# State-space stage of the second block: channels in rows and tokens in columns, two heads at once on halves of the array

## The chip, the cores and the metric

The kernel runs on one core of one Trainium2 chip, as one launch. The metric is the device time of that launch in microseconds (us), lower is better. The core has five engines that run side by side and meet through semaphores: TensorE (PE in the profile; its weight loads are PEld), VectorE (DVE), ScalarE (ACT), GpSimd (POOL) and SyncE (SP), which issues DMAs.

## The reference, cut to what matters

The program is two blocks of two layers each, on 256 tokens of width 1024, everything in float32. The first block (attention, Fourier and pooling branches and a large expert layer) is not touched by the change. The second block's layer is a hybrid mixer and a memory attention. Of the mixer this is the part that matters:

```
z_c, xbc_c, dt_c = columns of h @ w_in          # z_c: the gate, 1024 columns, the last before xbc_c
xs, bm, cm = split(silu(causal_conv(xbc_c)))    # xs: 16 heads of 64 channels; bm, cm: 2 groups of 128
dt = softplus(dt_c + dt_bias);  acs = cumsum(dt * a)
y_h = (mask * exp(acs_l - acs_s) * (cm @ bm^T)) @ (xs_h * dt_h)     # one 256 x 256 causal product a head
yc  = (y + d_skip * xs) * silu(z_c)
yc  = rms_norm(yc, ssm_norm_w)                  # over all 1024 channels of a token
out = concat([ya, yb, yc]) @ w_out              # ya, yb: two attentions, each times silu of its gate
```

## The kernel before

The kernel is written as a row of stages. In each stage a function per engine is run (`run_stage`), and a stage begins when all engines have left the one before. Within a stage the order on each engine is the order in which its function writes the instructions; counted semaphores (`products`, `ready_v`, `ready_a`, `gated`, `emptied`, `filled`, ...) tie the engines together. Weights come through a ring of SBUF buffers (`ring`, `lent`), loaded by SyncE in the order of a plan and freed by the product that used them last. A float32 product `pe.matmul(...)` shows as two MATMUL records in the trace, a float32 transpose as one.

For the change three stages of a layer of the second block matter; each runs once per layer, so twice in all.

1. The attention stage (`pair_attention`, called from `second_attention`): 16 pairs of heads. Between its own products PE has a "filler": the projection of the last two blocks of 512 columns of `w_in` (`W2_LAST`, the most of the gate z_c), two k-steps per pair of heads, with tokens in rows: L1469 is a product with 128 tokens as stationary operand and 512 weight columns as moving operand. ACT takes the finished banks out at L3108.

2. A stage that turns the convolved channels into rows of tokens, `x_rows` (L1036).

3. The state-space stage (`ssm_stage`). PE forms cb = cm bm^T for two groups (L3184, L3185). Then for each head h of 16: ACT makes the decays (L3309, L3310, then the exponential L3321, into one of two buffers); DVE multiplies them with cb into `kernel_[h % 2]`, one of two buffers (L3252); PE does three products with the kernel as stationary operand and 64 channels as moving operand (L3194 to L3196), which gives tokens in rows and channels in columns. ACT may write decay h only after DVE has read decay h-2, and DVE may write kernel h only after PE has used kernel h-2. Beside the heads PE runs the generator `first_half`: four groups of four transposes of the gated attention output (L3162), taken out by ACT (L3318), and then 32 products of 512 columns with the first half of `w_out` (L3173). How many steps of it follow each head is written at L3197. DVE gates the attention rows (`gate`, L3293 and L3295), multiplies x by dt (`with_steps`) and by d_skip (`with_skip`, both L3208), and takes a group of eight heads out of PSUM in `rows_of` (L3222: add the skip; L3227: gate). PE then turns these rows (`turn_last`, L3138), ACT takes them out with the norm's gain (L3327), sums the squares of the rows (L3331), and PE multiplies with the second half of `w_out` (L3152, `second_half`). DVE adds the first half to the stream (L3235) and the second half times the inverse root (L3280). The program's next stage begins with transposes at L1080.

## Time and profile before

| what | value |
|---|---|
| median of 3 runs | 3571.42 us (3566.41 to 3573.07) |
| the profiled execution's own time | 3570.65 us |
| its span, first to last instruction | 3568.9 us |
| busy share of the span: PE, PEld, DVE, ACT, POOL | 75%, 37%, 66%, 20%, 42% |
| state-space stage of layer 0 | 3030.4 to 3110.5 us |
| state-space stage of layer 1 | 3397.9 to 3479.4 us |
| attention stage ahead of it in layer 0 | ends at about 3027 us |

Busy shares are averages over stages with different limits, so the two state-space stages have to be read by themselves. The rows come in a few forms. A row of stretches gives, for a stretch of the span, the busy time of each engine with its number of instructions, and the granted TensorE clock as a share of full speed. A row of the timeline gives a start, a busy time, the engine, the line, the tiles and sizes, and in brackets the idle time of the engine just before with what ended it. Consecutive instructions of the same kind are merged into one row ("x16").

### The profile page before, as it was taken

What the parts mean: (1) busy time and instruction counts of PE and PEld (TensorE: products, weight loads), DVE (VectorE), ACT (ScalarE), POOL (GpSimd) and SP (SyncE); (2) the same over time, 40 slices, a digit from 0 to 9 for tenths busy, and PEclk for the clock granted to TensorE, in tenths of its full rate; (3) what the DMA queues carried; (4) which work ended last, traced back from release to release, by engine and by line L of the source; (5) the groups of instructions that cost most, each with busy time, mean ns of one, the idle gap of its engine ahead of it and who ended that gap; (6) DMA issues with size and microseconds to landing.
All of it is one profiled execution on the core that took longest, in us unless ns stands there. A gap on an engine that the chain in (4) does not pass through costs nothing. (4 is left out here: it accounts for less than half of the span.)

```text
span 3568.9 us, 30576 instructions
## 1 busy us (share of the span) xinstructions
PE 2659.8 (75%) x8773; PEld 1336.0 (37%) x8773; DVE 2342.5 (66%) x5334; ACT 705.3 (20%) x1885; POOL 1484.0 (42%) x1582
## 2 busy tenths in 40 slices
PE   6998667876798666863287876098408899999998
PEld 2444633223462232211022463042102265565555
DVE  1232887988887778889855467977895546424642
ACT  1021100322123200310132220022003204311331
POOL 0000265775546665767772026667677400000000
PEclk8999878996899888986698998599759999999999
DMA  8657599999999999999998259999999753334322
GB/s 316 247 171 259 217 396 392 401 396 336 398 393 369 369 404 403 409 386 372 410 409 295 84 192 404 409 391 409 407 409 409 302 200 136 118 107 145 133 95 77
DMA packets 345649, 1086.52 MB, mean 304 GB/s; under 512 B 32656, under 2 KB 41356, under 8 KB 338188
## 3 DMA queue, kind: packets, MB, share of 16 engines
q0 software_dynamic: 227216, 849.45, 60.8%
q1 hardware_dynamic: 118268, 235.12, 18.6%
q8 instruction: 73, 1.20, 0.1%
q14 instruction: 92, 0.75, 0.1%
HBM read 1080.21 MB, written 4.24 MB: 304 GB/s over the span
## 5 line engine op out<-in xcount | busy, mean ns | idle before, releaser
L2447 ACT ACTIVATE heads<-common,dots 128x128 f32<-128x128 f32 x768 | 289.5, 398 | 627.9 <-PE psum L2463 490.5
L2503 POOL DMA_INDIRECT lent<-in_peer_u_dram,picks_u x274 | 258.2, 943 | 345.0 <-DVE picks_u L2199 173.9
L2413 DVE SCALAR_TENSOR_TENSOR lent<-lent,psum 128x1024 f32<-128x1024 f32 x274 | 326.2, 1218 | 40.8 <-DMA lent<-in_peer_u_dram,picks_u 35.9
L1214 PE MATMUL psum<-ring,turned 128*128 128x512 f32 (+1 forms) x800 | 326.2, 567 | 24.4 <-DVEq L478 6.4
L2463 PE MATMUL psum<-lent,heads 128*128 128x512 f32 x524 | 284.8, 636 | 41.9 <-DMA lent<-in_peer_v_dram,picks_u 29.1
L2463 PE MATMUL psum<-proj,heads 128*128 128x512 f32 x374 | 209.1, 652 | 137.9 <-ACT heads L2447 113.1
L2503 POOL DMA_INDIRECT lent<-in_peer_v_dram,picks_u x262 | 254.3, 971 | 104.0 <-issue 40.6
L1884 PE MATMUL psum<-ring,turned 128*128 128x512 f32 x512 | 238.3, 624 | 41.4 <-DVE mixed L1938 21.4
L2421 DVE SCALAR_TENSOR_TENSOR psum<-lent,dots,psum 128x512 f32<-128x512 f32 x262 | 197.6, 754 | 95.1 <-DMA lent<-in_peer_v_dram,picks_u 85.0
L2463 PE MATMUL psum<-turned,heads 128*128 128x512 f32 x258 | 144.3, 648 | 152.0 <-ACT heads L2447 132.5
L2413 DVE SCALAR_TENSOR_TENSOR proj<-proj,psum 128x1024 f32<-128x1024 f32 x195 | 233.5, 1219 | 31.7 <-DMA proj<-in_peer_u_dram,picks_u 25.4
L2503 POOL DMA_INDIRECT proj<-in_peer_u_dram,picks_u x195 | 183.5, 941 | 111.3 <-DVE proj L2413 79.0
L1214 PEld LDWEIGHTS psum<-ring,turned 128*128 128x128 f32 x800 | 152.8, 193 | 195.1 <-issue 175.7
L2503 POOL DMA_INDIRECT proj<-in_peer_v_dram,picks_u x187 | 176.0, 941 | 73.2 <-issue 32.5
L2503 POOL DMA_INDIRECT turned<-in_peer_u_dram,picks_u x135 | 129.7, 961 | 139.8 <-SPq L439 67.7
L2421 DVE SCALAR_TENSOR_TENSOR psum<-proj,dots,psum 128x512 f32<-128x512 f32 x186 | 140.2, 754 | 67.2 <-DMA proj<-in_peer_v_dram,picks_u 61.7
L2413 DVE SCALAR_TENSOR_TENSOR turned<-turned,psum 128x1024 f32<-128x1024 f32 x135 | 161.7, 1218 | 23.4 <-DMA turned<-in_peer_u_dram,picks_u 21.5
L2463 PEld LDWEIGHTS psum<-lent,heads 128*128 128x128 f32 x524 | 82.1, 189 | 240.5 <-DMA lent<-in_peer_v_dram,picks_u 216.0
L1884 PEld LDWEIGHTS psum<-ring,turned 128*128 128x128 f32 x512 | 101.6, 201 | 175.7 <-issue 143.5
L2463 PE MATMUL psum<-heads 128*128 128x512 f32 x130 | 74.4, 655 | 123.4 <-ACT heads L2447 115.1
L2463 PEld LDWEIGHTS psum<-proj,heads 128*128 128x128 f32 x374 | 61.0, 194 | 281.2 <-DMA proj<-in_peer_v_dram,picks_u 145.6
L2012 PE MATMUL psum<-turned,ring 128*128 128x256 f32 (+1 forms) x832 | 149.9, 334 | 4.3 <-DMA ring<-in_peer_wq_dram 3.4
(416 smaller groups left out, 4669.2 us busy)
## 6 DMA issues: line engine op xcount, KB each, us to landing
ring<-in_w_in_dram SPq DMA_DIRECT2D x37, 2048.0 KB, 9.0
ring<-in_peer_wq_dram SPq DMA_DIRECT2D x10, 2048.0 KB, 14.9
lent<-in_w_in_dram SPq DMA_DIRECT2D x9, 2048.0 KB, 8.2
ring<-in_w_out_dram SPq DMA_DIRECT2D x9, 2048.0 KB, 8.3
proj<-in_ada_w_dram POOLq DMA_DIRECT2D x14, 1024.0 KB, 6.7
heads<-in_ada_w_dram POOLq DMA_DIRECT2D x13, 1024.0 KB, 7.0
gate_rows<-in_ada_w_dram POOLq DMA_DIRECT2D x13, 1024.0 KB, 7.1
lent<-in_w_out_dram SPq DMA_DIRECT2D x5, 2048.0 KB, 8.1
```

The lines of the kernel that those rows point to most:

```text
L1214: mm = pe.matmul(psum[:, b % nb, 0:cols], lhs(k, it), w[:, kk, :], start=k == 0, stop=k == k_total - 1)
L1884: mm = pe.matmul(psum[:, 2 * ((q + i) % deep), :], turned_s[place][:, k, i * P:i * P + P], w[:, k, :], start=k == 0, stop=k == KD - 1)
L2012: mm = pe.matmul(psum[:, i % 3, 0:P * nt], w[:, k, (h % 4) * P:(h % 4) * P + P], turned_s[s][:, k, P * t0:P * (t0 + nt)], start=k == 0, st ...
L2413: dve.scalar_tensor_tensor(out=src, in0=src, scalar=1.0, in1=kept_row, op0=ALU.mult, op1=ALU.mult, accum_out=weight).then_inc(rows_used.se ...
L2421: dve.scalar_tensor_tensor(out=acc, in0=part, scalar=weight, in1=acc, op0=ALU.mult, op1=ALU.add)\
L2447: act.activation(diags[n % DIAGS], ident, ACT.Copy, scale=dots[:, j:j + 1]).then_inc(diag_ready.sem, 1)
L2463: pe.matmul(kept_row[:, 0:512], diags[n % DIAGS], row_slot(r)[:, 0:512], start=j == 0, stop=j == PICKS - 1).then_inc(pe_rows.sem, 1)
L2503: pool.indirect_dma_start(out=row_slot(r), out_offset=None, in_=tables_dram[which], in_offset=bass.IndirectOffsetOnAxis(ap=picks_u[:, t, j ...
```

## The change

The state-space stage is written the other way round, and what feeds it follows.

- **Products of a head pair.** `kernel_` becomes the moving operand and x times dt the stationary one: for a pair of heads c there are four products (`pair`): two of 64 stationary columns and 256 moving columns, one for each head, which write partitions 0 to 63 and 64 to 127 of one bank, and two of 128 moving columns for the second token tile. The result has channels in rows and tokens in columns. A pair waits for both kernels, so for `ready_v.at(2 * c + 2)`, and DVE writes kernels 2c+2 and 2c+3 only after pair c.
- **Skip.** x times d_skip is no longer added by DVE: after pairs 2, 3, 5 and 7 PE adds four products of it with the identity into the bank (`skip`).
- **Gate.** The 1024 gate columns are projected as channels in rows in the attention stage (`gate_product`: w_in as stationary operand, 256 tokens as moving operand, twice as many products of half the columns). The tokens' inverse root then lies along the columns, so DVE multiplies each of four pieces with `roots_row` (`with_root`) ahead of the tanh. The plan of loads takes the columns from 3336 on in two blocks ("gate2"), the end block starts at 3072 instead of 4096, and `roots_row` is kept at another place of `mixed`.
- **Out of PSUM.** `take_turned` gates straight out of PSUM into the layout that the `w_out` product wants, so `turn_last` and its evictions go. ACT squares each piece and multiplies it with the norm's gain (`square_and_gain`); DVE adds the four pieces of squares, and PE sums them over channels with four products with a column of ones between the two blocks of `second_half`.
- **Order.** The steps of `first_half` after each pair are `pieces = (2, 2, 4, 5, 5, 5, 5, 0)`, and DVE and ACT have their work at other heads.

```diff
-W2_FIRST, W2_REST, W2_LAST = [5], [0, 1, 2, 3, 4], [6, 7]
+W2_FIRST, W2_REST = [5], [0, 1, 2, 3, 4]
...
+        def gate_product(pe, bank, w, j, k):
+
+            for n in (2 * k, 2 * k + 1):
+                side, kk = n // KD, n % KD
+                c = 2 * j + side
+                mm = pe.matmul(bank[:, 256 * side:256 * side + 256], w[:, kk, c * P:c * P + P], second_home(l)[:, kk, :],
+                               start=kk == 0, stop=kk == KD - 1)
+            return mm
...
+        order = [(0, 0), (0, 1), (1, 0), (1, 1)]
+        pieces = (2, 2, 4, 5, 5, 5, 5, 0)
+        skips_after = {2: 0, 3: 1, 5: 2, 7: 3}
...
+        def pair(pe, c):
+
+            j = c // 2
+            pe.wait_ge(*ready_v.at(2 * c + 2))
+            if j >= 2 and c % 2 == 0:
+                pe.wait_ge(*gated.at(5 + j - 2))
+            y = psum[:, j % 2, 256 * (c % 2):256 * (c % 2) + 256]
+            for half in range(2):
+                pe.matmul(y[64 * half:64 * half + 64, :], x_dt[:, 0, c * P + 64 * half:c * P + 64 * half + 64],
+                          kernel_[half][:, 0:256], start=c % 2 == 0, stop=False)
+            for half in range(2):
+                mm = pe.matmul(y[64 * half:64 * half + 64, P:2 * P], x_dt[:, 1, c * P + 64 * half:c * P + 64 * half + 64],
+                               kernel_[half][:, 256:384], start=False, stop=False)
+            mm.then_inc(*products.one())
+
+        def skip(pe, j):
+
+            pe.wait_ge(*skipped.at(j // 2 + 1))
+            for c in (2 * j, 2 * j + 1):
+                for t in range(2):
+                    c0 = 256 * (c % 2) + t * P
+                    mm = pe.matmul(psum[:, j % 2, c0:c0 + P], x_rows[:, t, c * P:c * P + P], ident, start=False, stop=c % 2 == t == 1)
+            mm.then_inc(*products.one())
...
         def tensor(pe):
...
-            for h in range(16):
-                m = kernel_[h % 2]
-                pe.wait_ge(*ready_v.at(h + 1))
...
-                for _ in range(1 if h < 4 else 0 if h < 5 else 3 if h < 9 else 2):
+            for c in range(8):
+                pair(pe, c)
+                if c in skips_after:
+                    skip(pe, skips_after[c])
+                for _ in range(pieces[c]):
                     next(others, None)
...
+        def with_root(dve, j):
+
+            z = gates_t[:, j, :].rearrange("p (c t) -> p c t", c=2)
+            dve.tensor_tensor(out=z, in0=z, in1=roots_row.unsqueeze(1).broadcast_to([P, 2, 256]), op=ALU.mult)\
+               .then_inc(*scaled.one())
...
+        def take_turned(dve, j):
+
+            after = [c for c in skips_after if skips_after[c] == j][0]
+            dve.wait_ge(*products.at(pair_done(after) + 1))
+            dve.scalar_tensor_tensor(out=y_piece(j).rearrange("p c t -> p (c t)"), in0=silu_t[j], scalar=HALVED, in1=psum[:, j % 2, :],
+                                     op0=ALU.mult, op1=ALU.mult).then_inc(*gated.one())
...
                 if h >= 2:
-                    dve.wait_ge(*products.at(summed(h - 2)))
+                    dve.wait_ge(*products.at(pair_done(h // 2 - 1)))
...
+                if h < 4:
+                    gate_rows_of(dve, h)
+                if 1 <= h < 5:
+                    with_root(dve, h - 1)
                 if h == 4:
+                    with_skip(dve, 0)
+                elif h == 5:
                     masked(1)
...
+            def square_and_gain(j):
+                act.wait_ge(*gated.at(j + 5))
+                act.activation(squares_t[j], y_piece(j).rearrange("p c t -> p (c t)"), ACT.Square).then_inc(*squared.one())
+                act.wait_ge(*squared.at(j + 1))
+                for e in range(2):
+                    c = 2 * j + e
+                    ins = act.activation(y_t[:, 8 + c, :], y_t[:, 8 + c, :], ACT.Copy, scale=column("ssm_norm_w_2", 8 * l + c))
+                ins.then_inc(*emptied.one())
...
-            for t in range(2):
-                act.activation(squares[:, t, :], y_v[:, t, 1024:2048], ACT.Square,
-                               accum_out=stats[:, t:t + 1]).then_inc(*ready_a.one())
+                if h in (9, 11, 15):
+                    square_and_gain((9, 11, 15).index(h))
+            square_and_gain(3)
```

On PE, at the place where the head products end their first part and the `w_out` products (L3173, 128x512) begin, the order before is this: heads 3, 4 and 5, then three of the large products.

```order
L3194 MATMUL psum<-turned,heads 128x64
L3195 MATMUL psum<-turned,heads 128x64
L3196 MATMUL psum<-turned,heads 128x64
L3162 MATMUL psum<-common,mixed 128x128 x4
L3194 MATMUL psum<-turned,heads 128x64
L3195 MATMUL psum<-turned,heads 128x64
L3196 MATMUL psum<-turned,heads 128x64
L3194 MATMUL psum<-turned,heads 128x64
L3195 MATMUL psum<-turned,heads 128x64
L3196 MATMUL psum<-turned,heads 128x64
L3173 MATMUL psum<-ring,lifted 128x512 x3
```

The same place of PE in the changed kernel: pair 1, the last eight transposes (L3159), pair 2, the first skip (L3219), and the `w_out` products (L3170 there).

```order
L3206 MATMUL psum<-heads,turned 64x256 x2
L3209 MATMUL psum<-heads,turned 64x128 x2
L3159 MATMUL psum<-common,mixed 128x128 x8
L3206 MATMUL psum<-heads,turned 64x256 x2
L3209 MATMUL psum<-heads,turned 64x128 x2
L3219 MATMUL psum<-common,turned 128x128 x4
L3170 MATMUL psum<-ring,lifted 128x512 x4
```

Six heads still stand ahead of the first large product, now as three pairs, and four products of the skip have come between.

On DVE, the order before from kernel 3 (L3252) to kernel 5, which the first large product stands behind:

```order
L3252 TENSOR_TENSOR heads<-heads 128x384
L3293 SCALAR_TENSOR_TENSOR gate_rows<-gate_rows,proj 128x512
L3295 SCALAR_TENSOR_TENSOR mixed<-gate_rows,mixed 128x512
L3252 TENSOR_TENSOR heads<-heads 128x384
L3240 TENSOR_TENSOR heads<-psum,tables 128x256
L3241 TENSOR_TENSOR heads<-psum,tables 128x128
L3208 TENSOR_TENSOR turned<-turned,soft 128x2x512
L3252 TENSOR_TENSOR heads<-heads 128x384
```

The same piece of DVE in the changed kernel, from kernel 3 (L3313 there) to kernel 5; L3253 is `with_root`, L3240 is the row of `scale_rows`:

```order
L3313 TENSOR_TENSOR heads<-heads 128x384
L3261 SCALAR_TENSOR_TENSOR gate_rows<-gate_rows,proj 128x512
L3262 SCALAR_TENSOR_TENSOR mixed<-gate_rows,mixed 128x512
L3253 TENSOR_TENSOR proj<-proj,mixed 128x512
L3313 TENSOR_TENSOR heads<-heads 128x384
L3253 TENSOR_TENSOR proj<-proj,mixed 128x512
L3240 TENSOR_TENSOR turned<-turned,small_rows 128x2x512
L3313 TENSOR_TENSOR heads<-heads 128x384
```

The multiplications by the root have come in (there are four ahead of kernel 5, two of them here), the skip's scaling has moved ahead of kernel 5, and the mask of the second group and the dt scaling have moved behind it.

## Rows read from the trace of the kernel before

**Rows 1.** Stretches of both stages: us, busy (count) by engine, PEclk, DMA, GB/s.
```profile
3030.40:3044.40 14.00, 9.64 (x60) 8.73 (x61) 12.60 (x21) 14.00 (x34) 0.00 (x0) 0.88 0.01 2
3044.40:3109.80 65.40, 65.34 (x206) 33.17 (x205) 21.33 (x44) 17.80 (x47) 0.00 (x0) 0.97 0.27 96
3397.90:3412.60 14.70, 11.56 (x61) 10.73 (x61) 13.23 (x22) 14.66 (x36) 0.00 (x0) 0.70 0.00 1
3412.60:3478.70 66.10, 66.06 (x205) 33.47 (x205) 20.68 (x43) 17.17 (x45) 0.00 (x0) 0.96 0.27 96
```
**Rows 2.** Timeline of DVE in layer 1 (its first row: layer 0).
```profile
3033.30 0.56 DVE L3252 TENSOR_TENSOR heads<-heads 128x384 f32<-128x384 f32 x1 [1.00 <-ACT heads L3321]
...
3400.82 0.56 DVE L3252 TENSOR_TENSOR heads<-heads 128x384 f32<-128x384 f32 x1 [1.00 <-ACT heads L3321]
3401.30 0.69 DVE L3293 SCALAR_TENSOR_TENSOR gate_rows<-gate_rows,proj 128x512 f32<-128x512 f32 x1
3402.02 0.69 DVE L3295 SCALAR_TENSOR_TENSOR mixed<-gate_rows,mixed 128x512 f32<-128x512 f32 x1
3402.62 0.55 DVE L3252 TENSOR_TENSOR heads<-heads 128x384 f32<-128x384 f32 x1
...
3409.38 1.23 DVE L3208 TENSOR_TENSOR turned<-turned,soft 128x1024 f32<-128x1024 f32 x1
3410.64 0.56 DVE L3252 TENSOR_TENSOR heads<-heads 128x384 f32<-128x384 f32 x1
```
**Rows 3.** Timeline of PE, both layers.
```profile
3044.44 4.39 PE L3173 MATMUL psum<-ring,lifted 128*128 128x512 f32 x6
...
3412.59 5.26 PE L3173 MATMUL psum<-lent,lifted 128*128 128x512 f32 x6
...
3440.23 0.33 PE L3194 MATMUL psum<-turned,heads 128*128 128x64 f32 x2
...
3442.61 0.33 PE L3194 MATMUL psum<-turned,heads 128*128 128x64 f32 x2
...
3450.15 1.04 PE L3138 MATMUL psum<-common,mixed 128*128 128x128 f32 x8
3451.02 13.90 PE L3152 MATMUL psum<-ring,lifted 128*128 128x512 f32 x32
3464.76 13.90 PE L3152 MATMUL psum<-lent,lifted 128*128 128x512 f32 x32
```
**Rows 4.** Stretches of layer 1, the granted clock in the third last column.
```profile
3410.00:3414.00 4.00, 3.65 (x13) 2.83 (x13) 3.90 (x6) 3.94 (x11) 0.00 (x0) 0.50 0.00 0
3414.00:3418.00 4.00, 4.00 (x9) 1.66 (x7) 0.72 (x2) 1.55 (x4) 0.00 (x0) 0.56 0.00 0
3418.00:3422.00 4.00, 4.00 (x18) 2.35 (x17) 0.81 (x2) 1.32 (x3) 0.00 (x0) 1.00 0.00 0
```
**Rows 5.** Timeline of PE in the first block: a whole-array form and the form of halves.
```profile
1297.71 2.06 PE L1323 MATMUL psum<-tables,proj 128*128 128x256 f32 x8
1299.69 1.08 PE L1329 MATMUL psum<-tables,proj 128*64 128x256 f32 x8
```
**Rows 6.** Timeline of PE: whole-array products of 256 columns, and the attention's filler.
```profile
3113.89 10.60 PE L1218 MATMUL psum<-turned,ring 128*128 128x256 f32 x48 [1.03 <-DVE turned L1097]
...
3387.93 1.98 PE L1469 MATMUL psum<-ring,turned 128*128 128x512 f32 x4
```
**Rows 7.** Groups by line of the stage, layer 1: xcount | busy, mean ns | idle before.
```profile
L3227 DVE SCALAR_TENSOR_TENSOR mixed<-gate_rows,mixed 128x512 f32<-128x512 f32 x4 | 2.6, 688 | 0.1
L3301 ACT ACTIVATE gate_rows<-proj 128x512 f32<-128x512 f32 x8 | 4.9, 619 | 0.3 <-PEq L419 0.3
L3318 ACT ACTIVATE lifted<-psum 128x512 f32<-128x512 f32 x4 | 2.3, 583 | 0.0
L3321 ACT ACTIVATE heads<-heads 128x384 f32<-128x384 f32 x16 | 8.3, 519 | 0.3
L3309 ACT ACTIVATE heads<-proj,soft 128x256 f32<-128x256 f32 x12 | 6.0, 503 | 11.5 <-DVE heads L3252 11.5
```

More of the change, by code:

```diff
@@ L1462, in fill @@
             g = 0
-            for key, tiles, lhs, _ in filler:
+            for key, tiles, piece, _ in filler:
                 w = take(pe, key)
@@ new lines, in with_root, with gate_rows_of @@
+        def with_root(dve, j):
+            z = gates_t[:, j, :].rearrange("p (c t) -> p c t", c=2)
+            dve.tensor_tensor(out=z, in0=z, in1=roots_row.unsqueeze(1).broadcast_to([P, 2, 256]), op=ALU.mult)\
+               .then_inc(*scaled.one())
+        def gate_rows_of(dve, n):
+            t, i = order[n]
+            y, g, th = gate_piece(n)
+            dve.wait_ge(*step_a.at(n + 1))
+            chain(dve, step_v, dve.scalar_tensor_tensor(out=th, in0=th, scalar=1.0, in1=g, op0=ALU.add, op1=ALU.mult))
+            dve.scalar_tensor_tensor(out=y, in0=th, scalar=HALVED, in1=y, op0=ALU.mult, op1=ALU.mult).then_inc(*gated.one())
@@ new lines, in gate_piece, with gate_turned @@
+        def gate_piece(n):
+            t, i = order[n]
+            g0 = 768 if i == 0 else 2312 + 512 * i
+            return y_v[:, t, 512 * i:512 * i + 512], proj2[:, t, g0:g0 + 512], silu_gates[:, t, 512 * i:512 * i + 512]
+        def gate_turned(dve, j):
+            dve.wait_ge(*step_a.at(j + 5))
+            chain(dve, step_v, dve.scalar_tensor_tensor(out=silu_t[j], in0=silu_t[j], scalar=1.0, in1=gates_t[:, j, :],
+                                                        op0=ALU.add, op1=ALU.mult))
```

176 lines of the change are left out of this document (79 added, 97 removed).

## The prediction

> **What bounds the kernel now.** I read the stretches of the two state-space stages first, then the timeline of DVE and of PE in them, and last the granted clock.
>
> The stretches [rows 1] cut each stage in two. In the first 14.0 us (layer 0) and 14.7 us (layer 1) ACT is busy all the time and DVE 12.6 and 13.2 us, while PE's 9.6 and 11.6 us are spread out: this part is set by the ACT-DVE chain of the heads. In the rest PE is busy 65.34 of 65.40 us and 66.06 of 66.10 us, while DVE and ACT have two thirds of the time free. So the time of a stage is the time at which PE gets its first `w_out` product plus the PE work that is left then. Work taken off DVE or ACT in the second part is worth nothing; work put on them in the first part moves the whole stage.
>
> I count from T0, the start of the first kernel product on DVE: 3033.30 in layer 0 and 3400.82 in layer 1 [rows 2]. Nothing ahead of it changes. Before, the first `w_out` product starts at T0 + 11.14 (3044.44) and T0 + 11.77 (3412.59), and the last one's start of its row plus 13.90 gives the end, 3478.66 in layer 1, T0 + 77.84 [rows 3]. Layer 0 is PE-busy to 3109.74 by the same rule, T0 + 76.44 [rows 1, 2].
>
> The layers differ by the clock. In layer 1 the granted clock is 0.50, so 1.2 GHz, from 3410 on at the latest, 0.56 over the stretch to 3418, so low until about 3417.5, and full, 2.4 GHz, from 3418 on [rows 4]: the first six `w_out` records take 5.26 us there, 4.39 in layer 0 [rows 3], where full clock would be 5 x 0.427 + 0.59 = 2.72 (0.427 is 13.74 us between the two starts of L3152 over 32 records [rows 3]). So the low clock costs 2.5 us behind the first product in layer 1 and 1.7 in layer 0.
>
> **Part by part: the PE work behind the first `w_out` product.** At full clock.
>
> - The 64 products with `w_out` stay: 128 records of 0.427 = 54.6 us.
> - Heads before: ten (6 to 15). The period of two steps and a head is 3442.61 - 3440.23 = 2.38 [rows 3], less 4 x 0.427 leaves 0.67 a head, 6.7 us. Transposes before: 16 (L3138), 0.87 for eight (3451.02 - 3450.15 [rows 3]), 1.74 us. Sum before 63.1; 77.84 - 11.77 - 2.5 = 63.6, so 0.5 is unexplained, and I keep it.
> - Pairs after: five (3 to 7). The halves form exists in the trace: L1329, eight records of 256 columns in the 128*64 form, takes 1.08 us, while the same count and columns on the whole array takes 2.06 [rows 5]. So the two halves run at the same time: four steps of 0.216 (10.60 us for 48 records [rows 6]) and a tail of about 0.2. A pair is two steps of 0.216 and two of 0.108 (0.87 over 8 [rows 3]), so 0.65, plus the changes of form. From start to start L1323 takes 1299.69 - 1297.71 = 1.98, where 8 x 0.216 is 1.73: 0.25 for changing form and back. Together 0.90, for five pairs 4.5 us.
> - Skips after: three (1 to 3) of four products of 128 columns, two records each: 8 x 0.108 = 0.87, three times, 2.6 us.
> - Sum of squares: four products with one moving column. No row has one; the bounds are nothing (hidden behind the large products) and twice the 0.87 of eight 128-column records. I take 0.9.
> - Sum after: 54.6 + 4.5 + 2.6 + 0.9 + 0.5 = 63.1, against 63.6. PE saves 0.5 us per layer there and no more: what it saves in heads (2.2) and transposes (1.7) it gives back as skip and sum.
>
> The Trainium skill ("TensorEngine Tiling (Array Packing)", Key Properties) says that changing the tiling mode drains the array, which speaks against a form that is entered and left eight times a layer. The trace agrees with a small price, the 0.25 us above [rows 5]; without it the pairs' 4.5 us would be 3.3.
>
> **When the first `w_out` product can start.** It stands behind pair 2 and the first skip, so behind kernel 5. DVE's steps, start to start [rows 2]: a kernel 0.48, a gating of attention rows 0.72 + 0.60. Head 0 is thus 1.80 as before (3402.62 - 3400.82). A multiplication by the root (128x512) has no row; bounds are 0.48, the smaller kernel product, and 0.72, the chained gate; the nearest row is L3227, 0.69 busy [rows 7], and such a one shows 0.60 from start to start (3402.62 - 3402.02 [rows 2]), so 0.61. Heads 1 to 3: 2.41 each. Head 4: kernel 0.48, root 0.61, skip scaling 1.26 (3410.64 - 3409.38). Kernel 5 starts at 1.80 + 3 x 2.41 + 2.35 = T0 + 11.4, against T0 + 9.8 before, and ends at 12.0. So the four roots and the skip scaling (3.7) put 1.6 us more on this chain than the mask and dt scaling that left it.
>
> ACT must not be later. Its tanh of a gate piece now waits for the root, at heads 3 to 6, and behind it stand an eviction and the exponential: 0.62 + 0.58 + 0.52 busy [rows 7], at most 1.7 us, and DVE needs the exponential 2.4 us after that root. It fits for heads 3, 4 and 5; for head 6 the exponential ends near T0 + 13.1, about when pair 2 is done and DVE can use it. If it did not fit, up to 1 us a head.
>
> Then PE: pair 2 (0.95 with its entry) and skip 0 (0.87) end at T0 + 13.8 at full clock, and at about T0 + 15.3 at half clock. PE has less to do than before in this part (pairs of 0.9 for two heads of 0.67), and before it was not enough: the clock was low until 3417.5 [rows 4], T0 + 16.7. I take low clock until T0 + 16.7 in layer 1 and, where its cost was 0.8 us less and the first product 0.6 earlier, until T0 + 15.6 in layer 0, and so a first product at T0 + 15.3 in both.
>
> - Layer 0: 15.3 + 63.1 = T0 + 78.4, against 76.44: +2.0, and with 0.15 for what is still slow +2.1.
> - Layer 1: 15.3 + 63.1 + 0.7 (half of the 1.4 us at low clock) = T0 + 79.1, against 77.84: +1.3.
>
> **What lies beside other work.** The gate's filler in the attention stage: four records of 512 columns, 4 x 0.427 = 1.71 us, become eight of 256 at 0.216 = 1.73 [rows 3, 6]: 0.02 us for each of 16 places, 0.3 us a layer, and PE is the busy engine there; bounds 0 and 1 us a layer. Bytes and number of loads stay. ACT's evictions of it lose an operand and stay hidden. In the second part DVE loses 5.3 us (L3222, L3227) and gains four takes out of PSUM (2.8), three additions of squares (2.1); ACT loses L3327 and L3331 and gains four squares at 0.62 and eight 256-column copies at 0.50 [rows 7]: all against 63 us of PE. At the stage's end the last piece is ready for `w_out` about 0.7 (DVE) + 0.6 + 2 x 0.4 (ACT) + waits, 2.9 us, after skip 3, and PE has eight large products, 6.8 us, in front. The inverse root starts after 13.7 us of `second_half`; the next bank is due 0.9 + 6.8 us later, and the two evictions that wait for the root are 0.75-us instructions in the same 7.7 us (estimate from L3227's 0.69): hidden. The last product and its eviction stay as they are.
>
> Between two pairs PE has four or five large products, 3.4 or 4.3 us, and DVE must make two kernels with what stands between them. The tightest are pair 3 (kernel 6, dt scaling, gating, kernel 7: 0.48 + 1.26 + 0.72 + 0.56 and waits, 3.2) and pair 7 (kernel 14, two additions 1.3, squares 0.7, kernel 15: 3.1 and waits). I cost it at nothing; if the cover is gone, PE waits by the excess.
>
> **Sum.** 2.1 + 1.3 + 2 x 0.3 = +4.0 us on the profiled execution's 3570.65 (span 3568.9 and 1.7 around it), 3574.7; the median of the runs shown lies 0.8 higher, so 3575.
>
> **Rivals.**
>
> 1. *The clock is up when the large products come.* The order gives PE dense work from pair 2 on, and in layer 0 the clock was at 0.88 over the first part [rows 1]. Then the first product is at T0 + 13.8 and the end at T0 + 76.9 in both layers: +0.5 and -0.9, with the filler +0.2 in all, 3571.5. Against it: layer 1 of before had more PE work there and stayed low.
> 2. *PE waits for kernels* (slower). Both kernel buffers are now held by a pair, so DVE cannot work ahead during a pair. For it: margins of 0.2 to 1.2 us at pairs 3 and 7 out of my own additions, and ACT's head 6. It decides once DVE needs more than the 3.4 or 4.3 us that PE covers. If pairs 3 to 7 each come 1 us late: 5 x 1 x 2 = +10, 3585.
> 3. *The halves do not overlap here* (slower). Then a pair costs 0.65 more, eight a layer: 5.2 x 2 on top, 3585. Against it stands the row of L1329 with the very form [rows 5].
> 4. *It is faster.* I find no mechanism above 1 us a layer except that low clock vanishes entirely (2.5 and 1.7 us), which with rival 1 is -1 to -2 us, 3569; to be beyond 0.2% something that I do not see must leave the path.
>
> **Chances.** Forecast 0.50, rival 1 0.22, rival 2 0.13, rival 3 0.04, rival 4 0.11. 0.2% is 7.1 us, about what a measurement of this kernel can tell from no change; the forecast and rival 1 lie inside it. Rivals 2 and 3 are slower beyond it, and so is 0.04 of the forecast's own upper side. Rival 4 is beyond it for 0.08. That gives faster 0.08, same 0.71, slower 0.21. Range: from 3566 (rival 1 with the scatter of the runs, 3566.41 to 3573.07) to 3585.
>
> **What would show it.** In the changed trace: kernel 5 on DVE at T0 + 11.4; the first L3170 at T0 + 15.3 (13.8 for rival 1); L3206 records in twos at one time, a pair near 0.9 us at full clock; no idle PE with DVE as releaser between the first L3170 and the end (rival 2 would show it at L3206); the last L3186 row ending near T0 + 78.5 and 79.1. I am wrong if kernel 5 comes before T0 + 10.5 or after 12.5, if PE waits at L3206, or if the attention stage changes its length by over 1 us.

## The result, and the profile after

The changed kernel takes 3578.72 us (median of 29 runs, 3574.68 to 3584.27) against 3571.72 for the kernel before on the same chips (29 runs, 3565.12 to 3578.44). The ratio is 1.0019 (95% interval 1.0013 to 1.0025): +7.0 us, with an interval of +4.6 to +8.9. It lies inside the predicted range, 3.7 us above the predicted 3575.

The profiled execution took 3580.82 us. The head of its page and the busy times, in which nothing stands out (PE, DVE, ACT and POOL are as busy as before within 0.2% of their time and PEld 1.6% more, on a span 10.1 us longer):

```profile
span 3579.0 us, 30794 instructions
PE 2662.3 (74%) x8885; PEld 1357.5 (38%) x8885; DVE 2347.2 (66%) x5342; ACT 704.2 (20%) x1869; POOL 1483.1 (41%) x1582
```

The stretches of the two state-space stages after, cut at the first `w_out` product, answer to [rows 1]. Each pair runs from the first cb product to the first `w_out` product, and from there to the end of the last one (us, busy time and count of PE, PEld, DVE, ACT and POOL, the granted clock, DMA share, GB/s):

```profile
3035.28:3052.64 17.36, 9.64 (x56) 7.26 (x57) 15.53 (x26) 16.13 (x38) 0.00 (x0) 0.85 0.01 1
3052.64:3117.10 64.46, 64.45 (x201) 30.02 (x200) 19.87 (x42) 15.58 (x35) 0.00 (x0) 0.99 0.28 98
3406.99:3424.04 17.05, 9.06 (x56) 6.81 (x57) 15.22 (x26) 15.73 (x37) 0.00 (x0) 0.86 0.00 1
3424.04:3488.81 64.77, 64.77 (x201) 30.16 (x200) 20.18 (x42) 15.89 (x36) 0.00 (x0) 0.98 0.28 98
```

The form of the stage has stayed: a first part with PE half idle, then PE busy without a gap. The first part has grown by 3.3 and 2.4 us, and the second has shrunk by only 0.9 and 1.3.

DVE in layer 1 after, from kernel 0 (T0 = 3409.87) on, as in [rows 2]:

```profile
3409.87 0.56 DVE L3313 TENSOR_TENSOR heads<-heads 128x384 f32<-128x384 f32 x1 [1.00 <-ACT heads L3395]
...
3413.47 0.68 DVE L3253 TENSOR_TENSOR proj<-proj,mixed 128x512 f32<-128x512 f32 x1
3414.07 0.55 DVE L3313 TENSOR_TENSOR heads<-heads 128x384 f32<-128x384 f32 x1
...
3419.94 1.22 DVE L3240 TENSOR_TENSOR turned<-turned,small_rows 128x1024 f32<-128x1024 f32 x1
3421.08 0.55 DVE L3313 TENSOR_TENSOR heads<-heads 128x384 f32<-128x384 f32 x1
...
3422.81 0.56 DVE L3313 TENSOR_TENSOR heads<-heads 128x384 f32<-128x384 f32 x1 [0.66 <-ACT heads L3395]
```

A root costs 0.60 from start to start, and kernel 5 starts at 3421.08, T0 + 11.21.

PE of the same layer after, as in [rows 3]:

```profile
3421.68 0.65 PE L3206 MATMUL psum<-heads,turned 128*64 128x256 f32 x4 [2.62 <-DVE heads L3313]
3422.16 0.39 PE L3209 MATMUL psum<-heads,turned 128*64 128x128 f32 x4
3422.48 1.77 PE L3219 MATMUL psum<-common,turned 128*128 128x128 f32 x8
3424.04 4.70 PE L3170 MATMUL psum<-lent,lifted 128*128 128x512 f32 x8
3428.68 0.65 PE L3206 MATMUL psum<-heads,turned 128*64 128x256 f32 x4
3429.16 0.39 PE L3209 MATMUL psum<-heads,turned 128*64 128x128 f32 x4
3429.48 1.16 PE L3219 MATMUL psum<-common,turned 128*128 128x128 f32 x8
3430.47 4.46 PE L3170 MATMUL psum<-lent,lifted 128*128 128x512 f32 x10
3434.86 0.65 PE L3206 MATMUL psum<-heads,turned 128*64 128x256 f32 x4
...
3460.29 13.90 PE L3186 MATMUL psum<-ring,lifted 128*128 128x512 f32 x32
3474.02 0.95 PE L3194 MATMUL psum<-common,gate_rows 128*128 128x1 f32 x8
3474.83 13.98 PE L3186 MATMUL psum<-lent,lifted 128*128 128x512 f32 x32
```

The first `w_out` product (L3170) starts at T0 + 14.17, the last one (L3186) ends at 3488.81, T0 + 78.94. Behind the first one no row of PE has idle time in brackets, in either layer.

Where the 10.1 us between the two profiled spans lie (start to start; the last column is after less before):

| stretch | before | after | difference |
|---|---|---|---|
| everything ahead of the attention stage of layer 0 | 2967.41 | 2972.21 | +4.80 |
| attention stage and transposes, layer 0 | 63.00 | 63.07 | +0.07 |
| state-space stage, layer 0 | 79.33 | 81.81 | +2.48 |
| between (memory attention, layer 1's first stages) | 225.2 | 225.2 | 0 |
| attention stage and transposes, layer 1 | 63.00 | 64.69 | +1.69 |
| state-space stage, layer 1 | 80.72 | 81.82 | +1.10 |
| to the end | 90.2 | 90.2 | 0 |

So there are three questions: whether the two stages lost what they lost for the reasons that were forecast; what the 1.6 us ahead of layer 1's stage are; and what the 4.8 us are, in a part whose code the change does not touch.

### The profile page after: what moved, and what is told of

Read it like the earlier page. It is cut to its first block and busy times, and to the rows that moved or that the text cites. A ratio compares the mean times of both kernels' runs of the same rounds, so it can differ in the third digit from the quotient of the medians.

```text
span 3579.0 us, 30794 instructions
## 1 busy us (share of the span) xinstructions
PE 2662.3 (74%) x8885; PEld 1357.5 (38%) x8885; DVE 2347.2 (66%) x5342; ACT 704.2 (20%) x1869; POOL 1483.1 (41%) x1582
```

## The experiments

The ratios are to the kernel before, run on the same chip, with the 95% interval. The medians come from more than one chip: the kernel before took 3570.11 us beside before_again, after_again, both_late and warm, and 3570.00 or 3570.53 beside the others, which ran on another chip; medians are best compared inside one of the two groups, and the ratios throughout. In all of them T0 is the first kernel product of the stage. This table has the numbers read from each trace, layer 0 / layer 1:

| kernel | kernel 5 at T0 + | first `w_out` at T0 + | stage, us | median, us | ratio |
|---|---|---|---|---|---|
| before | 9.80 / 9.82 | 11.14 / 11.77 | 79.3 / 80.7 | 3571.72 | 1 |
| after | 11.21 / 11.21 | 14.48 / 14.17 | 81.8 / 81.8 | 3578.72 | 1.0019 [1.0013, 1.0025] |
| before_again | 9.81 / 9.80 | 11.76 / 11.75 | 80.5 / 80.5 | 3570.23 | 0.9995 [0.9986, 1.0004] |
| after_again | 11.21 / 11.20 | 14.57 / 14.24 | 81.8 / 81.8 | 3578.26 | 1.0018 [1.0009, 1.0027] |
| before_four_more | 12.05 / 12.05 | 14.00 / 14.00 | 81.7 / 82.1 | 3576.63 | 1.0022 [1.0012, 1.0033] |
| root_late | 9.80 / 9.83 | 12.21 / 12.24 | 78.8 / 78.8 | 3571.24 | 1.0006 [0.9997, 1.0015] |
| skip_late | 10.68 / 10.88 | 12.10 / 12.30 | 79.6 / 79.8 | one run | |
| both_late | 9.00 / 8.54 | 10.41 / 9.96 | 77.9 / 77.5 | 3571.73 | 1.0001 [0.9992, 1.0010] |
| quarter_skip | 11.21 / 11.21 | 13.18 / 12.94 | 79.2 / 77.5 | one run | |
| warm | 11.21 / 11.21 | 13.62 / 13.61 | 80.2 / 80.2 | 3574.13 | 1.0009 [1.0000, 1.0019] |
| before_signals | 9.81 / 9.80 | 11.75 / 11.75 | 80.8 / 80.6 | 3570.79 | 0.9997 [0.9988, 1.0006] |
| before_pe_pad | 9.80 / 9.80 | 11.13 / 11.55 | 77.6 / 79.3 | 3571.86 | 1.0012 [1.0003, 1.0021] |
| best | 8.11 / 8.10 | 5.48 / 5.47 | 74.9 / 74.9 | 3564.74 | 0.9982 [0.9973, 0.9991] |
| best_cold | 9.57 / 8.89 | 6.64 / 6.59 | 76.1 / 76.0 | 3565.87 | 0.9987 [0.9978, 0.9996] |

### Both kernels once more

No edit.

> The kernel before once more, unchanged, as the measure of scatter. All theories: ratio 1.000, inside 0.1%; the two state-space stages (first cb product to end of the last w_out product) again 79.3 and 80.7 us but for the clock, whose low stretches may fall elsewhere and move each by up to 2 us.

> The changed kernel once more, unchanged. Theory A (the loss is the later first w_out product, about 1.1 to 2.5 us a layer, plus 0.1 us a layer in the attention stage): +4 to +6 us, 0.11 to 0.17%, with both stages again near 81.8 us. Theory B (part of the loss is the place where the low clock falls): the stages or the transposes before them differ from the first profile by 1 us or more and the total moves with them. Theory C (something outside of the second block became slower): the start of layer 0's attention stage, 2972 us in the profile against 2967 before, is late again.

The two medians are 8.0 us apart, and the ratio (1.0018) is that of the result. Two things in the kernel before's own second profile matter. Its layer 0 stage is 1.2 us longer than in the first profile (80.54 for 79.33), with the same instructions: the clock was low over T0 + 2.7 to 16.4, where the first profile had it low over T0 + 1.9 to 5.4 and 12.2 to 15.6. And its transposes ahead of that stage took what the changed kernel's take in layer 1. The transposes (L1036 before, L1042 after), from the timelines of PE: the profiled run before in layer 1, the second profile of before in layer 0, and after in layer 1:

```profile
3395.01 1.94 PE L1036 MATMUL psum<-common,lifted 128*128 128x128 f32 x16 [0.71 <-PEq L419]
```
```profile
3027.71 3.55 PE L1036 MATMUL psum<-common,lifted 128*128 128x128 f32 x16 [0.72 <-PEq L419]
```
```profile
3402.43 3.56 PE L1042 MATMUL psum<-common,lifted 128*128 128x128 f32 x16 [0.72 <-PEq L425]
```

The stretch around the last of these three has the granted clock at 0.57 (third last column):

```profile
3402.00:3406.00 4.00, 3.56 (x16) 3.28 (x16) 1.43 (x3) 0.60 (x1) 0.00 (x0) 0.57 0.65 248
```

So the 1.6 us ahead of layer 1's stage is one short stage that happened to fall into a low stretch of the clock. In the unchanged kernel it happens too; it is not a cost of the change, and the pair of profiles makes the change look worse by it.

### More work ahead of kernel 5 in the kernel before

Four more products on DVE, one behind each of kernels 1 to 4, with a result that nothing uses:

```diff
+                if 1 <= h < 5:
+                    dve.tensor_tensor(out=y_v[:, h % 2, 1024:1536], in0=x_rows[:, 0, 0:512], in1=x_rows[:, 1, 0:512], op=ALU.mult)
```

> The kernel before with four DVE instructions more, of 128x512 like the multiplication by the root, after kernels 1 to 4 (they write to a place that is written over later). Theory A: kernel 5 starts near T0 + 12.1 instead of 9.8, the first w_out product 2.3 us later, each stage 2 to 2.3 us longer: about 4.5 us in all, 0.12%. Rival (ACT sets this part, so DVE has room): under 1 us a layer.

The last of the four, and kernel 5 behind it, on DVE in layer 0:

```profile
3037.84 0.69 DVE L3257 TENSOR_TENSOR mixed<-turned 128x512 f32<-128x512 f32 x1
...
3039.70 0.56 DVE L3252 TENSOR_TENSOR heads<-heads 128x384 f32<-128x384 f32 x1
...
```

Kernel 5 and the first `w_out` product move by the same 2.25 us (9.80 to 12.05, 11.75 to 14.00). The stages become 1.1 and 1.6 us longer than those of before_again (81.7 and 82.1 for 80.5), less than 2.25 and less than was expected, because less of PE's dense work lies in the low stretch then: the clock rises at T0 + 16.3 and 17.3, and 14.0 is nearer to that than 11.75. So DVE work ahead of kernel 5 alone gives each stage of the kernel before about the loss that the change gives it (1.5 us a stage on the means). The kernel as a whole is slower by 6.6 us, interval 4.3 to 11.8. The two stages explain 2.7 of that; the profiled execution was the fastest of its eight (3570.01), with the earliest first block of all profiles, so the trace doesn't show where the rest lies.

### The roots moved behind kernel 5, in the changed kernel

```diff
-                if 1 <= h < 5:
-                    with_root(dve, h - 1)
...
                 elif h == 5:
+                    with_root(dve, 0)
                     masked(1)
...
                 elif h == 7:
                     take_turned(dve, 0)
+                    with_root(dve, 1)
                 elif h == 8:
                     gate_turned(dve, 1)
+                    with_root(dve, 2)
                 elif h == 9:
                     take_turned(dve, 1)
+                    with_root(dve, 3)
```

(The tanh of pieces 4 to 7 comes at heads 6, 7, 10 and 11 on ACT.)

> The changed kernel with the four multiplications by the root moved behind kernel 5 alone, each tanh behind its root; the skip stays where it is. Theory A: kernel 5 near T0 + 9.8 to 10.3 (less the 2.4 us of the roots, but ACT then sets part of it), the first w_out product 1 to 1.5 us sooner and each stage as much shorter: 2 to 3 us in all. Rival (PE work): unchanged within 0.5 us.

Kernel 5 is back at T0 + 9.8 and the stages fall from 81.8 to 78.8, 3.0 us each, twice what was expected: 2.3 and 1.9 of it as the first `w_out` product that comes earlier (14.5 and 14.2 to 12.2), the rest in the clock, which was low only over T0 + 3.0 to 9.9 here and no longer fell into the dense part. By the ratios to the kernel before on its own chip (1.0006 for 1.0018) the kernel is some 4 us faster than the changed one; the bare medians, of two chips, are 7.0 apart.

### The skip moved back by one pair

```diff
-        skips_after = {2: 0, 3: 1, 5: 2, 7: 3}
+        skips_after = {3: 0, 4: 1, 5: 2, 7: 3}
...
-                if h == 4:
-                    with_skip(dve, 0)
-                elif h == 5:
+                if h == 5:
                     masked(1)
                 elif h == 6:
+                    with_skip(dve, 0)
+                elif h == 7:
                     with_steps(dve, 1)
                     gate_turned(dve, 0)
...
```

What follows on DVE, up to head 10, comes one head later too.

> The changed kernel with only the skip's scaling moved behind kernel 5 and the first two skips one pair later; the roots stay. One look, read by the trace. Theory A: kernel 5 near T0 + 10.0 (11.2 less 1.25), first w_out product near T0 + 12 (the skip of 1.0 to 1.7 us is behind it now), stage 1.2 to 1.5 us shorter. Rival (PE work): unchanged.

Kernel 5 comes at T0 + 10.7 to 10.9, only 0.3 to 0.5 earlier and not the 1.2 of the skip's scaling. DVE in layer 0 shows why, kernel 5 waits for ACT:

```profile
3046.41 0.69 DVE L3253 TENSOR_TENSOR proj<-proj,mixed 128x512 f32<-128x512 f32 x1
3047.61 0.56 DVE L3313 TENSOR_TENSOR heads<-heads 128x384 f32<-128x384 f32 x1 [0.52 <-ACT heads L3394]
```

So ACT has the decay of head 5 ready only 0.3 to 0.5 us before DVE asks for it in the changed kernel, and DVE work taken off this chain by itself pays by that much and no more. The first `w_out` product comes 2.4 and 1.9 us earlier, since PE has no skip in front of it, and the stages are 2.2 and 2.0 us shorter.

### Both moved

The two edits above together (with root 0 behind kernel 4, 1 behind 5, 2 and 3 behind 8 and 9).

> The changed kernel with the four multiplications by the root and the skip's scaling moved behind kernel 5, the first skip after pair 3 and the second after pair 4, and the tanh of the gate pieces later; same work. Theory A (the chain of DVE ahead of kernel 5 sets the stage): kernel 5 starts near T0 + 8.3 to 9.0 instead of 11.2 (then ACT's evictions set it), the first w_out product near T0 + 10.5 instead of 14.3, the skip moves behind it (1.0 us), so each stage is 2.5 to 3 us shorter, in all 5 to 6 us, level with the kernel before or 1 us below. Rival (the PE work in the second part is what grew): each stage shorter by under 1 us. Rival (both kernel buffers held by a pair): PE waits at pairs 3 and 4, since DVE has 2.5 us more to do there, and the gain is given back.

The first `w_out` product is at T0 + 10.4 and 10.0, ahead of where it was before the change, and the stages take 77.9 and 77.5 us, 3.9 and 4.3 less than those of the changed kernel. The median is 6.5 us below that of after_again, and the kernel takes the time of the kernel before (ratio 1.0001). PE has no wait behind its first `w_out` product, so the kernels of pairs 3 and 4 are still in time. With the same instructions in another order (DVE's and ACT's work, and PE's first two skips one pair later) the loss of the change is gone, to within 0.1%. Its stages are even 2.6 and 3.0 us shorter than those of before_again, and yet the whole is no faster: that is the excess ahead of the second block, see the open part below.

### Three quarters of the skip left out

```diff
-            for c in (2 * j, 2 * j + 1):
-                for t in range(2):
+            for c in (2 * j + 1,):
+                for t in (1,):
```

It leaves out three of the four products of each skip.

> The changed kernel with one of the four products of each skip, so three quarters of the skip are left out of the result. One look, read by the trace. All else the same. If PE work counts one for one, 12 products of 0.22 us at full clock go, 2.6 us a layer, a little more where the clock was low: stage 79.2 instead of 81.8. If PE had slack there: unchanged.

Layer 0 has the clock pattern of the changed kernel (low over T0 + 2.4 to 5.9 and 12.7 to 16.1, there 2.4 to 5.8 and 12.6 to 16.0), so it is the layer to compare. The first skip there on PE:

```profile
3044.73 0.77 PE L3219 MATMUL psum<-common,turned 128*128 128x128 f32 x2
3045.29 2.77 PE L3170 MATMUL psum<-ring,lifted 128*128 128x512 f32 x3
```

The stage is 2.65 us shorter; 24 records of 0.108 are 2.6. PE's work in this stage counts one to one. In layer 1 (77.5) the clock ran differently as well, and nothing is read from it.

### The clock held up by dummy products

Ahead of pairs 0, 1 and 2, where PE waits for DVE, four, one and two large products into a bank that is not in use:

```diff
+            pe.wait_ge(*read_v.at(1))
             for c in range(8):
+                if c < 3:
+                    for _ in range((4, 1, 2)[c]):
+                        pe.matmul(psum[:, 2, :], conv[:, 8, 0:128], x_dt[:, 0, 0:512], start=True, stop=True)
                 pair(pe, c)
```

> The changed kernel with seven large products of no use (128x512 into a free bank) in PE's idle time ahead of pairs 0, 1 and 2. Clock theory: the granted clock then stays full from pair 0 on or comes up earlier; the 0.8 and 1.1 us that the low clock cost behind the first w_out product and 0.9 us in the skip go, each stage 1 to 2 us shorter, in all 2 to 4. Rival (the clock is not what costs): the same within 1 us, or 1 us longer a layer where a product of no use delays a pair.

The stretches of layer 0, from T0 on, cut at the first `w_out` product (the stage itself starts at 3029.45), with the clock at 1.00 in both:

```profile
3032.30:3045.94 13.64, 10.97 (x61) 6.02 (x60) 12.81 (x23) 12.31 (x30) 0.00 (x0) 1.00 0.00 1
3045.94:3109.62 63.68, 63.67 (x202) 29.81 (x200) 20.74 (x42) 16.38 (x37) 0.00 (x0) 1.00 0.28 99
```

Both stages take 80.16 us where the change takes 81.8: the low clock costs the changed kernel 1.65 us a stage. Kernel 5 has not moved, so the dummies cost nothing. Of the 1.65, the first product gives 0.6 to 0.9 (13.62 for 14.17 to 14.48) and the rest lies behind it. The median is 4.1 us below that of after_again.

This run has a partner in the kernel before, below: a stage in which the clock was full from T0 + 9.0 on. The two together give the price of the change with the clock taken out, as far as one stage of each can.

### What the change adds outside the stage

The first kernel is the kernel before with the change's two further semaphores and its other place of `roots_row`. The second has 38 products of one column in the final stage. They are to make PE's program as long as the changed kernel's; in the trace they are 76 records, where the change adds 112 (8885 - 8773).

```diff
-    every = [products, read_v, read_a, step_v, step_a, ready_v, ready_a, ready_g, loaded, stored, filled, emptied, gated, scaled]
+    squared, skipped = signal("squared"), signal("skipped")
+    every = [products, read_v, read_a, step_v, step_a, ready_v, ready_a, ready_g, loaded, stored, filled, emptied, gated, scaled,
+             squared, skipped]
...
-    roots_row = mixed[:, 2048:2304]
+    roots_row = mixed[:, 1664:1920]
```

```diff
+        def tensor(pe):
+            for _ in range(38):
+                pe.matmul(psum[:, 7, 0:1], ones, ones[:, 0:1], start=True, stop=True)
...
```

> The kernel before with nothing of the change but two more semaphores created and the place of the row of roots in mixed. The trace of the second block explains about 4 us of the 7 to 8 that the changed kernel loses. Theory C (something that comes with these two slows the first block by 3 to 4 us): 1.001, and the second block starts near 2971 us in the profile. Theory D (the first block's time scatters from program to program or run to run, whatever the edit): 1.000, inside 0.1%.

> The kernel before with 38 tiny products of no use on PE in the final stage, beside the last additions, so that PE's program has the length of the changed kernel's (6253 instructions for 6215); no instruction ahead of it is touched. The changed kernel and its variants lose 4 to 5 us more than their second block shows, in a first block whose instructions are word for word the same. Theory E (the length or place of the program in memory does it): 1.0010 to 1.0015, with the second block's start near 2970 us. Theory F (it is something else of the program, or a chance of each build): 1.000, inside 0.1%.

The semaphores and the other place cost nothing (ratio 0.9997). The kernel with the pad is slower: its ratio is 1.0012, an interval of 1.1 to 7.5 us, while the medians (3570.53 and 3571.86) are 1.3 us apart. The ratio alone is what was expected if the length of the program were the cause, but the profile does not bear it out: its attention stage of layer 0 starts at 2964.94, the second earliest of all, where 2970 was expected. The padded products themselves can account for it: they lengthen the end of the program by 5.4 us (95.6 us behind the last state-space stage, for 90.2), and the two stages are shorter than in before_again by 2.9 and 1.2 us through the clock. Its layer 0, from T0 on, cut at the first `w_out` product:

```profile
3030.80:3041.95 11.15, 9.31 (x52) 9.04 (x53) 10.79 (x18) 11.15 (x28) 0.00 (x0) 0.69 0.01 2
3041.95:3105.60 63.65, 63.61 (x206) 32.59 (x205) 21.28 (x44) 17.76 (x47) 0.00 (x0) 1.00 0.27 99
```

The unchanged stage has been seen at 77.6 us here and at 80.8 in before_signals. Those 3.2 us are the clock alone. And at full clock PE's work in its dense part is 63.61 us, against 63.67 for the changed stage in the kernel with the dummies.

### A version that beats both kernels

It is the kernel with both moved, and further: PE's large products start behind pair 1, with the last two groups of transposes between them, and with them ACT's evictions; the gating of the attention rows is at kernels 0, 1, 3 and 4; the roots come behind kernels 5, 7, 8 and 9; three dummy products hold the clock.

```diff
-        pieces = (2, 2, 4, 5, 5, 5, 5, 0)
+        pieces = (2, 5, 4, 5, 5, 5, 4, 0)
...
+                        if b == t == 0 and k == 3:
+                            for n in (2, 3):
+                                turned_one(n)
+                                yield
...
+            pe.wait_ge(*read_v.at(1))
+            for _ in range(3):
+                pe.matmul(psum[:, 2, :], conv[:, 8, 0:128], x_dt[:, 0, 0:512], start=True, stop=True)
...
-                if h < 4:
-                    gate_rows_of(dve, h)
+                if h in (0, 1, 3, 4):
+                    gate_rows_of(dve, (0, 1, None, 2, 3)[h])
...
+                if h == 4:
+                    evict(0)
+                    evict(1)
...
```

> The kernel with both moved, and beside it: the gating of the last two attention pieces after kernels 3 and 4, so that pair 1 comes sooner; three w_out products between pair 1 and the last eight transposes (30 of the 36 steps before pair 7's skip instead of 28); and three large products of no use ahead of pair 0, for the clock. Theory A (the stage is the time of the first w_out product plus the PE work left): the first w_out product near T0 + 6.5 and the PE work behind it 66 us instead of 64.7, so the last w_out product ends near T0 + 73 (74.6 and 75.1 with both moved, 78.9 changed kernel), each stage 2 us shorter than with both moved; in all about 4 us below it, 3 to 4 us below the kernel before. Rival (ACT, with a decay chain of 1.24 us a head and four evictions, cannot give pairs 1 and 2 sooner, so PE idles between them by what it starts earlier): no more than 0.5 us a layer.

> The fastest version without its three products of no use ahead of pair 0. Clock theory: low clock from about T0 + 3 until the window after the dense work begins, so 1 to 2 us more a layer in the stage, the first w_out product near T0 + 6 to 7. Rival (PE is dense enough from pair 1 on): the same stage length within 0.3 us. In all between -8 and -3 us against the kernel before in the second block.

It takes 3564.74 us where the kernel before takes 3570.00: 0.9982 [0.9973, 0.9991]. The timeline of PE and the stretches of layer 1:

```profile
3400.77 2.84 PE L3238 MATMUL psum<-turned,lifted 128*128 128x512 f32 x6 [0.39 <-DVE heads L3313]
3404.12 0.65 PE L3214 MATMUL psum<-heads,turned 128*64 128x256 f32 x4 [0.51 <-DVE heads L3324]
...
3406.39 0.65 PE L3214 MATMUL psum<-heads,turned 128*64 128x256 f32 x4 [0.28 <-DVE heads L3324]
3406.87 0.39 PE L3217 MATMUL psum<-heads,turned 128*64 128x128 f32 x4
3407.19 2.84 PE L3178 MATMUL psum<-lent,lifted 128*128 128x512 f32 x6
```
```profile
3398.80:3407.20 8.40, 7.19 (x39) 4.17 (x39) 7.23 (x13) 8.33 (x20) 0.00 (x0) 1.00 0.01 2
3407.20:3473.70 66.50, 66.50 (x226) 32.10 (x224) 28.27 (x55) 22.84 (x53) 0.00 (x0) 1.00 0.26 95
```

The first `w_out` product is at T0 + 5.47, the stages take 74.9 us, and PE is busy 66.50 of the 66.50 us behind the first one. They are 6.9 us shorter than those of the changed kernel, 13.8 for the two, and the medians (after_again's and this, of two chips) are 13.5 apart; by the two ratios it is 12.9. Without the dummies (best_cold) the clock falls for 3.4 us near T0 + 2.3 and 3.2, the first product comes 1.1 us later and the stage is 1.1 to 1.2 us longer; in the medians that is 1.1 us, which these intervals cannot tell from none. How much of the gain over the kernel before needs the new form of the products stays open: no kernel of the old form was run with its large products as early or with dummies.

## Why the prediction was right, and where it was off

**The bound.** The stage as "the time of the first `w_out` product plus the PE work left" held in every run. DVE work ahead of that point moved the stage (before_four_more, root_late, both_late), PE work behind it counted one to one (quarter_skip), and DVE and ACT work behind it cost nothing: in the best version DVE is busy 28.27 us in the second part of layer 1, in the changed kernel 20.18, and PE does not wait.

**The chain.** Kernel 5 was forecast at T0 + 11.4 and came at 11.21 in both layers. The root, which had no row, was taken at 0.61 and is 0.60. ACT was forecast to be late first at head 6; kernel 6 waited 0.66 us for it, and with the pair's large products ahead of it nothing came of that. The margin was small, as forecast: in skip_late, with 1.2 us less on DVE, kernel 5 waited 0.52 us.

**PE's work.** Forecast 63.1 against 63.6. At full clock the rows of two kernels now give both sides: 63.61 before (before_pe_pad, layer 0) and 63.67 after (warm, layer 0). So the change saves PE nothing there, where 0.5 was forecast. The terms: a pair takes 0.80 (3429.48 - 3428.68) and 0.12 for going into its form (4.39 from 3430.47 to the next pair at 3434.86, for ten records of 0.427 = 4.27): together 0.92, forecast 0.90. The skip takes 0.99 (3430.47 - 3429.48), forecast 0.87: the change back to the whole array falls on it, and that was not in its term. The squares take 0.81 (3474.83 - 3474.02), forecast 0.9. The skip's three times 0.12 is the largest part of the miss of 0.6; 0.2 of it no term shows.

**The first product and the clock.** It was forecast at T0 + 15.3 with low clock, or 13.8 with full clock (rival 1). It came at 14.48 and 14.17, between the two. Pair 2 ran at full clock (0.80 from its start to the skip's), the skip almost all at low clock (1.56 us in layer 1, and 3052.64 - 3050.78 = 1.86 in layer 0, where 0.99 is the full-clock price), and the clock rose 1.5 and 2.2 us behind the first product. The stretch around it:

```profile
3422.00:3426.00 4.00, 4.00 (x19) 2.72 (x16) 3.28 (x6) 3.18 (x9) 0.00 (x0) 0.61 0.00 0
```

So the step "low until T0 + 16.7 and 15.6" was right about the end (16.4 and 16.0), and wrong about the beginning: the forecast had pair 2 and the skip both at half clock, but the clock was low in two pieces, T0 + 2.7 to 6.1 and 13.0 to 16.4 in layer 1, and pair 2 lay between them. The 15.6 was also luck: 3.4 us at low clock from a first product at T0 + 11.14 on, as its reasons have it, end at 14.5.

**Where the ends agree by luck.** The stages end at T0 + 78.93 and 78.94, forecast 78.4 and 79.1. Three misses nearly cancel there: the first product came 0.8 and 1.1 us earlier than forecast, PE's work is 0.6 longer, and the low clock behind the first product cost 0.8 and 1.1 us (64.45 and 64.77 less 63.67) for the 0.15 and 0.7 forecast. An earlier first product was in part paid back with more low clock behind it.

**The halves and rivals 2 and 3.** The records of L3206 come in fours of 256 columns within 0.48 us (3429.16 - 3428.68), where four one after the other would take 0.86, so the halves overlap (rival 3 is out). No PE row behind the first L3170 names DVE as releaser, in either layer (rival 2 is out): both kernels of a pair were in time everywhere, the tightest places included.

**The filler.** Forecast +0.3 a layer, measured +0.07 in the attention stage (63.07 for 63.00 with the transposes at full clock). The term was made of rounding: eight times 0.216 against four times 0.427, a difference of 0.02 us that 16 places multiplied.

**The sum.** Forecast +2.1, +1.3 and +0.6, together +4.0. Measured in the pair of profiles: +2.5, +1.1 and +0.1, together +3.7, and +1.6 that belongs to a transposes stage at low clock. On the means of the profiles that follow the same order (four stages of before and before_again at 80.3 us, four of the change at 81.8) the state-space stages give +3.1, the attention stages +0.1 and the transposes +0.8 (low clock in one layer of two in both profiles of the change, in one of the two profiles of before). That is +4.0 again, but the agreement is luck in part: the 0.8 of the transposes is the clock's and was in no term, and it stands in for 0.5 that the filler did not cost. Without the clock the price would be 80.16 - 77.63 = +2.5 a stage (warm against layer 0 of before_pe_pad), all of it 13.62 - 11.13 in the first product: of that 1.4 is kernel 5, and nearly all of the rest the skip (0.99). At the clock that was granted the price is less, 1.5 a stage, because the low clock costs the kernel before more (80.3 - 77.63 = 2.6 us a stage) than the changed one (1.65).

**What is left open.** The measured +7.0 us is about 3 us more than the forecast and more than the second block accounts for; no term of the prediction stands for it, and the median lies in the stated range because that range is 19 us wide. The prediction also took 0.2% for about what a measurement can tell from no change; with 29 runs of each the interval of the ratio, 0.13% to 0.25%, does tell this loss from none. By the profiles it lies ahead of the second block, where the changed kernel's instructions are the same as before. The start of the attention stage in the first profile of each:

```profile
2967.41 0.66 PE L1520 MATMUL psum<-heads 64*128 64x64 f32 x8 [0.99 <-PEq L419]
```
```profile
2972.21 0.66 PE L1525 MATMUL psum<-heads 64*128 64x64 f32 x8 [0.99 <-PEq L425]
```

Over all profiles this start scatters from 2960.2 to 2968 in the five built from the kernel before (mean 2965.3) and from 2966 to 2973 in the nine built from the change (mean 2969.4). One profile each is no measure, but the medians less what follows this start in each profile say much the same: 2964 to 2969 in the first family, 2969 to 2971 in those of the second that were run more than once. The gap has no single place: by the starts of the same PE records in the fourteen profiles the two means are 0.4 us apart at 200 us, 1.7 at 370, 2.4 at 1262 and 4.1 at 2850, while the scatter in a family (standard deviation) grows from 0.5 to between 2 and 3 us. It is not the two semaphores or the place of `roots_row` (before_signals), and the profile of a kernel with a longer PE program at its end does not show it (before_pe_pad). What remains is the differently laid out program and its other loads for the second block, which were not separated. Part of the +3 can also be chance: the interval of the ratio is 4.3 us wide, though its lower end, +4.6, is still above the +4.0 of the second block.

## What to carry to other kernels

Where one engine's dense run follows a serial chain of others, price a change as the time of the first dense instruction plus the work left on that engine, and count every instruction that goes ahead of it on the chain; here 3.7 us of new DVE work ahead of kernel 5, 1.4 more than what left that place, and one skip on PE (1.0) made the stage's whole loss at full clock, and the same DVE work behind that point cost nothing. A new form that saves an engine time in one place can give it back in the helpers that it needs (here skip and squares for heads and transposes), so sum both before looking for a gain. Judge a few us only after looking at where the clock was low in each profile: an unchanged stage was seen at 77.6 to 80.8 us.

## What the runs showed of the hardware that was not expected

- The granted clock fell and rose at moments that differed from execution to execution of the same stage: in unchanged stages it was low over T0 + 1.9 to 5.4 and 12.2 to 15.6, 2.7 to 16.4, or 2.2 to 9.0. With three dummy products, 2.84 us of PE work in a wait, it stayed at 1.00 through both stages (best); without them it fell for 3.4 us in each (best_cold).
- A short stage is hit in full: sixteen transposes take 1.94 us at full clock and 3.55 or 3.56 at low clock, in either kernel.
- Going from the whole array into the form of halves costs 0.12 us and so does the way back, 0.25 for both, as the first block's rows had said [rows 5].
- A float32 product with one moving column costs about 0.10 us a record at full clock (0.81 for eight), nearly as much as one of 128 columns (0.108), and 0.20 where the clock was 0.55, low for nearly all of the row below (12.14 for 61, before_pe_pad):

```profile
3554.16 12.14 PE L3414 MATMUL psum<-common 128*128 128x1 f32 x61 [1.12 <-PEq L419]
```
